# Rotary halves copied by ScalarE, row normalisation split in two and started per tile, small steps in another order

## The diff under test

The rotary's matrix and its products are gone; ScalarE copies the halves of each head across to the other partitions, and the sign lies in the sine table. Each norm now multiplies by the gain first and by the row scale after it, in two instructions. At the start, the first x tile is scaled as soon as it has come, ahead of weight piece 0. One conversion in the MLP stands behind the split of its first step; two transposes of the third block stand behind a group of products; the squares' unused output goes to another tile; each output tile is stored in two halves.

```diff
-    rope = np.stack([np.cos(ang), np.sin(ang)], 1).astype(f)
+    turned_sign = np.where(np.arange(P) < half, f(-1.0), f(1.0))[:, None]
+    rope = np.stack([np.cos(ang), np.sin(ang) * turned_sign], 1).astype(f)
...
-    turn = np.zeros((P, P), f)
-    turn[np.arange(half) + half, np.arange(half)] = -1.0
-    turn[np.arange(half), np.arange(half) + half] = 1.0
-    square = np.stack([np.eye(P, dtype=f), np.full((P, P), 1.0 / T, f), later, np.ones((P, P), f), turn], 1)
+    square = np.stack([np.eye(P, dtype=f), np.full((P, P), 1.0 / T, f), later, np.ones((P, P), f)], 1)
...
+        junk = place("junk", [P, 2, HALF], F32, y_at)
...
-                sp.wait_ge(h_ready, 8 + 4 * 6 + 2 * (t + 1))
-                sp.dma_start(ot[t], htok[:, t, :]).then_inc(out_sent, 16)
-            sp.wait_ge(out_sent, 16 * TILES)
+                for c in range(2):
+                    half = slice(c * HALF, (c + 1) * HALF)
+                    sp.wait_ge(h_ready, 8 + 4 * 6 + 2 * t + c + 1)
+                    sp.dma_start(ot[t][:, half], htok[:, t, half]).then_inc(out_sent, 16)
+            sp.wait_ge(out_sent, 16 * 2 * TILES)
...
 
-            def across_by_token(n, piece, use, between):
+            def across_by_token(n, piece, use, between, after):
 
...
                 hi_products(piece + 1, use + 1, 0)
+                after()
                 pe.wait_ge(h_lo, turned_at + 4)
...
                         last.then_inc(sb_out, 1)
-                    elif name == "rotate":
-
-                        pe.wait_ge(pair_free, use_of("rk", 1, L).count(3))
-                        pe.wait_ge(z_masked, Place(3, (L, 4)).count(1))
-                        pe.wait_ge(consts_in, 32)
-                        if i:
-                            pe.wait_ge(rope_sin, Place(0, (L, 2)).count(1))
-                        for j in range(2):
-                            last = mm(ps[:, 4 + j, :], turn, retqkv[:, 2 * j:2 * j + 2, i, :], True, True)
-                        last.then_inc(turned, 1)
                     elif name == "ret_scores":
...
-            across_by_token(Place(4), Place(first), Place(use0), turn_other)
+            across_by_token(Place(4), Place(first), Place(use0), lambda: None, turn_other)
...
-            def square_sum(n, t, c):
+            def square_sum(n, m, t, c):
...
-                act.activation(htok[:, t, half], xs[:, t, half], ACT.Square, scale=D ** -0.5,
+                if t:
+                    act.wait_ge(sq_ready, m.count(0) * 4 + c + 1)
+                act.activation(junk[:, c, :], xs[:, t, half], ACT.Square, scale=D ** -0.5,
...
                     convert(here + 1)
-                square_sum(mixer_norm, 0, 0)
-                square_sum(mixer_norm, 0, 1)
+                square_sum(mixer_norm, Place(L), 0, 0)
+                square_sum(mixer_norm, Place(L), 0, 1)
+                turned_hi(mixer_norm, 0, 0)
+                turned_hi(mixer_norm, 0, 1)
                 if not L:
                     convert(here)
-                turned_hi(mixer_norm, 0, 0)
-                turned_hi(mixer_norm, 0, 1)
-                square_sum(mixer_norm, 1, 0)
-                square_sum(mixer_norm, 1, 1)
+                square_sum(mixer_norm, Place(L), 1, 0)
+                square_sum(mixer_norm, Place(L), 1, 1)
                 if not L:
...
                                        ps[:, 6, :].rearrange("p (j t) -> p j t", j=2), ACT.Copy).then_inc(sb_hi, 1)
+                    elif name == "rotate":
+
+                        act.wait_ge(pair_free, use_of("rk", 1, L).count(3))
+                        act.wait_ge(rest_split, Place(3, (L, SB_H // 2)).count(1))
+                        if i:
+                            act.wait_ge(rope_done, Place(0, (L, 2)).count(1))
+                        swapped = ry[:, :, :, :].rearrange("p a e t -> p (a e) t")
+                        act.activation(swapped[0:P // 2], retqkv[P // 2:P, :, i, :], ACT.Copy)
+                        act.activation(swapped[P // 2:P], retqkv[0:P // 2, :, i, :], ACT.Copy).then_inc(turned, 1)
                     elif name == "ret_out":
...
-                square_sum(Place(7), t, c)
+                square_sum(Place(7), Place(3), t, c)
...
-            def scales(m, eps):
+            def scales(m, eps, arriving=False):
...
+                    if arriving:
+                        pool.wait_ge(x_in[t], 16)
+                        pool.sem_inc(x_ready, 2)
...
-            for t in range(TILES):
-                pool.wait_ge(x_in[t], 16)
-                pool.sem_inc(x_ready, 2)
...
-                scales(Place(L), NORM_EPS)
+                scales(Place(L), NORM_EPS, arriving=not L)
...
                             pool.wait_ge(turned, Place(i, (L, 2)).count(1))
+                            pool.wait_ge(consts_in, 32)
                             v = retqkv[:, :, i, :]
...
-            def norm_rows(n, m, t):
+            def gained(n, h, m, t, c):
+
+                q = quarter(t, c)
+                dve.wait_ge(x_ready, n.count(0) * 4 + (2 * t + c + 1))
+                dve.wait_ge(gain_in[h.slot(2)], h.count(1, 2) * 16)
+                dve.tensor_tensor(htok[:, t, q], xs[:, t, q], gain[:, h.slot(2), q], ALU.mult).then_inc(row_gained, 1)
+
+            def norm_rows(m, t):
...
-                dve.wait_ge(gain_in[n.slot(2)], n.count(1, 2) * 16)
...
-                    dve.scalar_tensor_tensor(out=htok[:, t, q], in0=xs[:, t, q], scalar=rstd[:, t:t + 1],
-                                             in1=gain[:, n.slot(2), q], op0=ALU.mult, op1=ALU.mult).then_inc(h_ready, 1)
+                    dve.wait_ge(row_gained, m.count(0) * 4 + (2 * t + c + 1))
+                    dve.tensor_scalar(htok[:, t, q], htok[:, t, q], rstd[:, t:t + 1], None, ALU.mult).then_inc(h_ready, 1)
...
                     + stage.fixed * FF_PAIRS
-                up(piece, use, count(0), 0, before=False)
+                up(piece, use, count(0), 0, before=False, ahead=False)
+                convert(piece + 3)
                 up(piece + 1, use + 1, count(1), 1)
...
                 before = (Place(1), Place(1), Place(0), Place(MIX_PIECES))
+
+                def row(t, c):
+                    if L:
+                        down_sum(*before, t, c)
+                    gained(mixer_norm, mixer_norm, Place(L), t, c)
+
+                row(0, 0)
+                row(0, 1)
                 if L:
-                    down_sum(*before, 0, 0)
-                    down_sum(*before, 0, 1)
                     convert(here + 1)
-                norm_rows(mixer_norm, Place(L), 0)
+                norm_rows(Place(L), 0)
                 if L:
-                    down_sum(*before, 1, 0)
-                else:
-                    convert(here)
+                    row(1, 0)
                 turned_lo(mixer_norm, 0, 0)
                 turned_lo(mixer_norm, 0, 1)
-                if L:
-                    down_sum(*before, 1, 1)
-                norm_rows(mixer_norm, Place(L), 1)
+                if not L:
+                    convert(here)
+                    row(1, 0)
+                row(1, 1)
+                norm_rows(Place(L), 1)
                 if not L:
...
                         dve.wait_ge(turned, part.count(1))
-                        if i:
-                            dve.wait_ge(rope_done, part.count(0))
+                        dve.wait_ge(consts_in, 32)
                         v, tmp = retqkv[:, :, i, :], ry[:, :, :, :].rearrange("p a e t -> p (a e) t")
-                        dve.tensor_tensor(tmp, ps[:, 4:6, :].rearrange("p b (h t) -> p (b h) t", h=2),
-                                          rope_c[:, 1:2, :].to_broadcast([P, RET_H, T]), ALU.mult).then_inc(rope_sin, 1)
+                        dve.tensor_tensor(tmp, tmp, rope_c[:, 1:2, :].to_broadcast([P, RET_H, T]), ALU.mult).then_inc(rope_sin, 1)
                         dve.wait_ge(rope_cos, part.count(1))
...
+            def wide_gained(t, c):
+                q = quarter(t, c)
+                dve.wait_ge(wide_ready, 2 * t + c + 1)
+                dve.wait_ge(gain_in[1], 3 * 16)
+                dve.tensor_tensor(htok[:, t, q], wide[:, t, q], gain[:, 1, q], ALU.mult).then_inc(row_gained, 1)
+
...
-                dve.wait_ge(gain_in[1], 3 * 16)
...
-                    dve.scalar_tensor_tensor(out=htok[:, t, q], in0=wide[:, t, q], scalar=wide_scale[:, t:t + 1],
-                                             in1=gain[:, 1, q], op0=ALU.mult, op1=ALU.mult).then_inc(h_ready, 1)
+                    dve.wait_ge(row_gained, 8 + (2 * t + c + 1))
+                    dve.tensor_scalar(htok[:, t, q], htok[:, t, q], wide_scale[:, t:t + 1], None,
+                                      ALU.mult).then_inc(h_ready, 1)
...
+            wide_gained(0, 0)
+            wide_gained(0, 1)
...
+            wide_gained(1, 0)
+            wide_gained(1, 1)
...
-            down_sum(*last_mlp, 0, 0)
-            down_sum(*last_mlp, 0, 1)
-            norm_rows(Place(7), Place(3), 0)
-            down_sum(*last_mlp, 1, 0)
```

(23 more changed lines are left out.)

## The program it belongs to

```python
# blocks 1 and 2
h = rmsnorm(x, g_mix[l])
q_r, k_r, v_r, g_r, q_s, k_s, v_s, gate_a, gate_b = split(h @ w_in[l])
q_r, k_r = rotary(q_r, pos), rotary(k_r, pos) * 128 ** -0.5   # 4 heads of 128
ret = head_group_norm(retention(q_r, k_r, v_r, log_gamma)) * silu(g_r)
sb = stick_breaking(q_s, k_s, v_s)                            # 8 heads of 128
x = x + (sigmoid(gate_a) * (ret @ p_ret[l]) + sigmoid(gate_b) * (sb @ p_sb[l])) @ w_out[l]
x = x + square(relu(rmsnorm(x, g_mlp[l]) @ w_up[l])) @ w_down[l]
# rotary: t1, t2 = halves of a head
concat([t1 * cos - t2 * sin, t1 * sin + t2 * cos])
# block 3: rms_norm, pooling and HGRN2 mixer, w_out_2, the same MLP; then a last rms_norm
```

## The kernel as it stood

| | |
|---|---|
| time before, median of 3 runs | 1282.72 us (1282.07 to 1284.2) |
| profiled execution: its own time, its span | 1279.49 us, 1277.7 us |
| busy: TensorE matmul, VectorE, ScalarE, GpSimd | 97%, 68%, 49%, 4% |
| granted TensorE clock, mean | 0.999 |
| DMA, mean over the span | 172 GB/s, 219.92 MB |
| weight piece, high part: ScalarE, 128x1024, mean of one | 1051 ns (402 times) |
| weight piece, low part: VectorE, 128x1024, mean of one | 1231 ns (402 times) |

### Its profile

The page is one execution under the profiler, slowest core; times in us unless marked ns, Lnnn a source line. Parts: engine busy times, 40 slices in busy tenths (PEclk is TensorE's granted clock), DMA queues, the critical chain, the costliest instruction groups (busy, mean ns, idle before and its releaser), DMA issues.

```text
span 1277.7 us, 17080 instructions
## 1 busy us (share of the span) xinstructions
PE 1233.7 (97%) x6842; PEld 1064.7 (83%) x6842; DVE 872.8 (68%) x1024; ACT 629.5 (49%) x827; POOL 55.0 (4%) x78
## 2 busy tenths in 40 slices
PE   4999999999999999999999999999989999999997
PEld 3888888788888887888888788888879997888886
DVE  4577767797566666667767887666677756766664
ACT  4455476644334434555576544443358456443442
POOL 0000110001000000000310001000010000100000
PEclk9999999999999999999999999999999999999999
DMA  5854455455555556655554555555656333555652
GB/s 199 273 159 160 138 165 159 158 176 187 171 197 182 183 194 199 191 148 161 152 162 151 164 174 188 193 179 186 213 165 190 100 100 132 185 182 192 197 181 98
DMA packets 162794, 219.92 MB, mean 172 GB/s; under 512 B 5680, under 2 KB 134064, under 8 KB 162736
## 3 DMA queue, kind: packets, MB, share of 16 engines
q1 hardware_dynamic: 162736, 219.11, 53.4%
HBM read 218.05 MB, written 1.05 MB: 171 GB/s over the span
## 4 chain that ended last, share of the span: by engine, by line
PE 83%; DVE 9%; ACT 4%; DMA 2%; issue 1%; POOL 0%; SPq 0%; DVEq 0%; POOLq 0%; ACTq 0%
PE ps L488 82%; DVE w_lo L1302 3%; DMA raw<-in_w_in_dram 1%; PE ps L520 1%; DMA xs<-in_x_dram 1%; ACT w_hi L887 1%; ACT carry L893 1%; DVE gates L1314 1%; ACT gates L1020 0%; DVE gtmp L1552 0%; DMA raw<-in_w_down_dram 0%; DVE gtmp L1547 0%; DVE ry L1479 0%; DVE ry L1482 0%; DVE retT L1308 0%
## 5 line engine op out<-in xcount | busy, mean ns | idle before, releaser
L488 PE MATMUL ps<-hT,w_hi 128*128 128x512 f32 (+1 forms) x1952 | 587.7, 367 | 1.6 <-DVE hT L1308 1.6
L1302 DVE TENSOR_TENSOR w_lo<-raw,w_hi 128x1024 fp32r<-128x1024 f32 x402 | 477.6, 1231 | 103.1 <-ACT w_hi L887 102.6
L887 ACT ACTIVATE w_hi<-raw 128x1024 fp32r<-128x1024 f32 x402 | 402.2, 1051 | 192.9 <-DMA raw<-in_w_up_dram 129.6
L488 PE MATMUL ps<-hT,w_lo 128*128 128x256 f32 x1696 | 455.3, 280 | 0.0
L488 PEld LDWEIGHTS ps<-hT,w_hi 128*128 128x128 f32 x1952 | 341.3, 189 | 64.1 <-DVE hT L1308 1.8
L488 PEld LDWEIGHTS ps<-hT,w_lo 128*128 128x128 f32 x1696 | 312.1, 189 | 2.4 <-issue 0.5
L488 PE MATMUL ps<-w_hi,uT 128*128 128x512 f32 x768 | 248.9, 396 | 5.0 <-DVE uT L1308 4.9
L893 ACT ACTIVATE carry<-ps 128x512 f32<-128x512 f32 x114 | 67.9, 595 | 254.8 <-PE ps L488 254.8
L488 PEld LDWEIGHTS ps<-w_hi,uT 128*128 128x128 f32 x768 | 144.3, 188 | 40.9 <-DVE uT L1308 6.4
L488 PE MATMUL ps<-w_lo,uT 128*128 128x512 f32 x384 | 151.8, 395 | 0.0
L488 PE MATMUL ps<-w_hi,hT 128*128 128x512 f32 (+1 forms) x480 | 143.5, 377 | 2.9 <-DVE hT L1308 1.5
(11 more groups left out here) (188 smaller groups left out, 946.9 us busy)
## 6 DMA issues: line engine op xcount, KB each, us to landing
raw<-in_w_in_dram SPq DMA_DIRECT2D x77, 1024.0 KB, 5.7
raw<-in_w_up_dram SPq DMA_DIRECT2D x48, 1024.0 KB, 5.4
raw<-in_w_down_dram SPq DMA_DIRECT2D x48, 1024.0 KB, 4.9
raw<-in_w_out_dram SPq DMA_DIRECT2D x12, 1024.0 KB, 5.1
raw<-in_p_sb_dram SPq DMA_DIRECT2D x8, 1024.0 KB, 5.1
raw<-in_p_ret_dram SPq DMA_DIRECT2D x8, 1024.0 KB, 5.0
xs<-in_x_dram SPq DMA_DIRECT2D x2, 512.0 KB, 6.9
gain<-in_g_mix_dram SPq DMA_DIRECT2D x2, 512.0 KB, 6.8
```

Source lines behind the costliest of these rows:

```text
L488: return pe.matmul(o, lhsT, rhs, start=start, stop=stop)
L887: act.activation(w_hi[:, s, half], raw[:, s, half], ACT.Copy).then_inc(hi_ready, 1)
L1302: last = dve.tensor_tensor(w_lo[:, s, half], raw[:, s, half], w_hi[:, s, half].bitcast(F32), ALU.subtract)
```

## Forecast, written ahead of the run

TensorE's work and waits were taken to bound the kernel; 7.6 + 4.7 + 3.5 + 0.9 = 16.7 us turned 1282.7 into 1266.0. The stated prediction was 1266.5 us, range 1262 to 1274.

## Timing with the edit

New time over old: 0.9895, so faster.

| | before | after |
|---|---|---|
| time, median of 4 runs | 1282.39 us (1279.42 to 1284.2) | 1267.89 us (1265.6 to 1268.28) |
| ratio, 95% interval | | 0.9895 [0.9879, 0.9911] |
| profiled execution: its own time, its span | 1279.49 us, 1277.7 us | 1267.56 us, 1265.8 us |
| granted TensorE clock, mean of that execution | 0.999 | 0.995 |
| TensorE matmul records, busy | 6842, 1233.7 us | 6826, 1231.1 us |

The kernel is faster by 14.5 us by the medians, and by 11.9 us between the two profiled spans. The two differ because the profiled execution of before was 2.9 us faster than the median of its runs, and that of after only 0.3 us. The granted clock, 0.999 against 0.995, is the likely reason; no clock is on record for the other runs of before in this comparison.

The account below looks back on a forecast made before the run.

Parts of the forecast that it names:

- The bound: Whole kernel: TensorE, busy for 97% of the span, sets the time; only its work and waits taken away count.
- The rotary: Two rotations in each of two layers, 1.93 us of TensorE each: about 7.6 us of TensorE work goes.
- The chain of copies as a way to lose: Rotary's copies, GpSimd multiplication and VectorE addition: if TensorE waited them out four times, 22 us return, giving 1288 us.
- The MLP: Three TensorE waits for the low part of uT, 4.9 us in all: about 4.7 us goes with conversion moved behind.
- The start: First tile normalised before weight piece 0 is converted; the piece sets the first product, by 15.1 against 18.64: 3.5 us.
- The end: Last norm: two scalings of 0.43 us replace 1.41 us, and the first half is sent earlier: 0.9 us taken.
- What was set at nothing: Later transposes in the second block and extra multiplications at the layer boundary: claimed to cost nothing.

## Review

### Why the prediction was right, and where its sizes were off

The main cause of the gain is TensorE's own path: the rotary's matrix products are gone (6.3 us), the three MLP waits are gone (4.9 us), and the work behind the first weight piece starts earlier (3.35 us between the two profiles). With the rotary alone put back the kernel took 1272.86 us, with the MLP order alone 1272.05 us, with the start alone 1270.14 us, against 1267.89 us. These medians come from two comparisons and scatter by more than a microsecond; the sizes are those of stretches and waits in the profiles.

- **The bound.** That TensorE sets the time, and that only its work and its waits count, held. VectorE gained 16 instructions and ScalarE eight; with the rotary's copies cut to a sixteenth the kernel took 1266.50 us, and the stretch of TensorE work around them stayed 120.40 us long.
- **The rotary, forecast 7.6 us.** The mechanism was right, the size was the mis-sized term: it measured 6.34 us. The step that failed took the 1.93 us that a row gives for a group of four products as the time that TensorE would get back. The next product starts 1.37 us after the group does, while the group is still counted as running, and is itself drawn out, 0.79 us against some 0.45 us for such a first product without the rotary: together 1.7 us. The length of the whole stretch, 123.56 against 120.40 us, gives 1.58 us for each rotary. Up to the retention's first scores it is 1.69 us (84.88 against 81.51 us for two); behind them the changed kernel is 0.21 us slower (38.89 against 38.68), for a reason that stays open. The Trainium skill, Perfetto Trace Analysis, section Identifying the Most-Contended Engine, says that matmul busy time is no good measure of how close a kernel is to its peak, because pipelined products look smaller in the trace. It says nothing of what a removed group gives back; here the row was larger than that, 1.93 us against 1.58.
- **The chain of copies as a way to lose.** Forecast as 22 us at worst and expected to be little, because the rotated tile would be read more than a weight piece later: it cost nothing, but by a narrower margin than that reason says. VectorE stood still for 2.3 us at one of the additions, for GpSimd's cosine product of up to 3.5 us, and a sine product beside that took 3.47 us instead of 1.23. The first rotated tile was read 8.2 us later (149.74 to 157.90), but the second only 0.57 us later; the kernel before had 5.41 us there. So the forecast of no cost came true, but its reason held for one tile of two, and that the second was in time was in part luck. With copies a sixteenth as long the margin was 2.2 us and the time around it the same.
- **The MLP, forecast 4.7 us.** Right: all 4.9 us of waiting for the low part of the squared activations went, and came back when the weight conversion alone was put back ahead of their split.
- **The start, forecast 3.5 us.** Right in cause and about in size: the weight's load and conversion set the first product, at 14.96 us against a forecast of 15.1 (the load landed 0.4 us sooner than in the profile before), and what follows is 3.35 us earlier in the two profiles (23.01 against 26.36 for the long run of products behind the first piece). With the start put back the first product came at 17.52, and in a second profile of the kernel before at 17.44, not at 18.64. So some of the 3.35 us belongs to the execution; over all seven profiles, three with the old start and four with the new, the means differ by 3.2 us.
- **The end, forecast 0.9 us.** About right: 0.8 us between the two profiles, from the start of the last sum on (7.0 against 6.2 us); it was not put back alone.
- **What was set at nothing.** The later transposes of the third block lost a little: TensorE's wait ahead of them fell from 2.0 to 0.6 us, but a new one of 1.55 us for the transposed rows came behind them, with no products left to cover the split. With 0.2 us more at the start of the second layer (1.20 against 1.02 us) both together cost about 0.4 us.
- **What the forecast did not have.** TensorE's clock. The profile of before showed it at 0.999, and the sum took that as its state. In ten further executions of the kernel before it lay between 0.991 and 0.999, with spans from 1276.1 to 1286.5 us. The profile of the changed kernel has three drops, 3.75 us; that is why the profiled spans differ by 11.9 us while the terms add to 15.0 us (6.3 + 4.9 + 3.4 + 0.8 - 0.4). Of the 0.7 us that this leaves, 0.6 us lies in the second layer, behind its 2.6 us wait for the squares of the head norm, with its MLP; I don't assign it.

By the medians of one comparison the gain is 14.5 us; against 26 runs of before beside the experiments, median 1280.66 us, it is 12.8 us. The forecast of 16.2 us lies above both. Of that the rotary's size explains 1.3 us; the rest, 0.4 to 2.1 us, is of the size of the clock's part (about 2 us by the estimate from the mean clocks), which was not tested.

### What to carry to other kernels

A group of pipelined products gives back less than the busy time of its row (here 1.58 us of 1.93), and more than the distance from its start to the next start (1.37 us); measure it as the difference of a whole stretch. On an engine that runs its steps in a fixed order, look for a long step that another engine doesn't yet need, standing inside a short chain that it does: moving one line freed 4.9 us. Copies on a half-idle engine are free only as long as the next reader is far enough away, so check the distance to the reader before their length, for the last tile of a chain too: here it fell from 5.4 to 0.57 us without showing in the time. And one profile is one execution: compare clocks before you compare spans.

### What the runs showed of the hardware

TensorE's granted clock drops after some waits of 2.6 us and not after others of the same length in the same kernel. In the profile of the changed kernel the products behind the 2.6 us wait for yT, the third block's transposed mixer output, ran at 0.50 of full speed, the 1.2 GHz level, for a stretch, and the clock then rose again, to 1.00 from 1060 us on:

```profile
1054.00:1056.00 2.00, 1.62 (x6) 1.30 (x7) 2.00 (x4) 2.00 (x4) 0.00 (x0) 0.81 1.04 404
1056.00:1058.00 2.00, 2.00 (x6) 1.62 (x5) 1.68 (x3) 1.75 (x3) 0.00 (x0) 0.50 0.11 43
1058.00:1060.00 2.00, 2.00 (x9) 1.55 (x9) 0.54 (x1) 1.43 (x3) 0.00 (x0) 0.84 0.00 0
```

(Windows view, columns as above.) Over the seven profiles a drop stands behind this wait in six, and behind the two waits of 2.6 us for the squares of the head norm in 8 of 14 cases. Shorter waits had one too: a wait of 2.2 us in the second profile of the kernel before, and one of 1.6 us in the third block in two variants. Two drops more or less are worth 2 to 3 us between executions that are otherwise alike, more than this change's smaller terms. The Trainium skill, TensorE: Matmul & The Clock Gate, Part 1: The HAM clock gate, says of the start of a kernel that the number of products at the low clock differs between runs of the same kernel. Here the drops in the middle differ in the same way: none in the first profile of before, five in the second.

The mean granted clock does not tell of the start. In both kernels a product with the low part of the first weight piece took 0.63 us (until 22.2 us before, until 20.7 us after), and 0.39 to 0.40 us later, while the windows view gives the granted clock there as 1.00.

A ScalarE copy that moves 64 partitions to the other 64 took 1.06 us for 1024 elements, as long as a pass over all 128 partitions with the same 1024 elements in a row (1051 ns in the profile page of the kernel before). So two half copies cost twice a whole one.

VectorE's multiplication of 512 float32 elements by a scale held per row took 0.48 us, and by another tile 0.69 us; scale and tile in one instruction had taken 0.75 us. So the norm in two instructions is longer for VectorE in sum (1.17 us against 0.75), and the part behind the row scale is shorter.
